# Weights laid out in contiguous runs, and buffers of their own for the first two tiles, in a hybrid decoder layer on eight cores

### Which function is being tuned?

```python
def mixer_inputs(x, norm_g, w_in, b_gate):
    p = einsum('btd,dc->btc', rmsnorm(x, norm_g), w_in)      # w_in 1024 x 2568
    u, q, k, v, o, gates = split(p)                           # 5 x 512 columns, 8 gates
...
def block(...):
    u, q, k, v, o, ig, lf = mixer_inputs(x, norm1, w_in, b_gate)
    pool_out = pool_mix(concat(pool_ctx, u), pos, w_pool, pool_scale)
    h, mstate = run_mlstm(q, k, v, ig, lf)                    # state C, n, m carried along the rows
    x = x + mixer_output(pool_out, h, o, head_gain, w_out)    # w_out 1024 x 1024
    x = x + channel_mixer(x, norm2, w_up, w_down)             # square(relu(x w_up)) w_down, 1024 x 4096 x 1024
    return x, u_ext[:, -15:], mstate
y = rmsnorm(block(...), norm_f)
```

### What was edited?

The host lays every large weight out so that each partition reads one run of 4096 float32 values per transfer, where before a transfer read runs of 512 or 1024 values. w_in becomes five blocks with a buffer and a key each, loaded in the order wo, wk, wv, wq, wu; the gate columns get a small buffer `wg` of their own. The second and third position (1 and 2) get a third and fourth set of per-tile buffers, which lie where w_up's blocks 2 and 3 will be; these two blocks are loaded after the first two tiles have left. The scheduler's estimates follow (rate 360e3, 128 descriptors a transfer), some loads of x and small tensors wait for other weights than before, and the DRAM-to-DRAM copy of `pool_s` moves behind. The edits that only rename a weight's key, or that index a buffer by `ix(pos)` in place of `pos % 2`, are cut.

```diff
-    SW_RATE = 320e3
+    SW_RATE = 360e3
...
-    w_in = din("w_in", [D, INC])
+    w_in = din("w_in", [5, 128, 4096])
...
-        wuq = sb("wuq", [128, 8, 1024], BF16); wkv = sb("wkv", [128, 8, 1024], BF16)
...
-        wo = sb("wo", [128, 8 * GO + 96], BF16)
...
+        GW = 36
+        wu, wq, wk, wv, wo = [sb(nm, [128, 8, 512], BF16) for nm in ('wu', 'wq', 'wk', 'wv', 'wo')]
+        wg = sb("wg", [128, 8 * GW + 96], BF16)
...
+        eo = [t_off["wup2"][0]]
...
+        for i in (2, 3):
+            xnT.append(se("xnT%d" % i, [128, 8, 128], BF16)); qT.append(se("qT%d" % i, [128, 4, 128], BF16))
+            kT.append(se("kT%d" % i, [128, 4, 128], BF16)); vt.append(se("vt%d" % i, [128, 4, 130], BF16))
+            og.append(se("og%d" % i, [128, 512])); zt.append(se("zt%d" % i, [128, 4, 128], BF16))
+            rows.append(se("rows%d" % i, [4, 5, 128])); tt.append(se("tt%d" % i, [4, 128]))
+            cols.append(se("cols%d" % i, [128, 24])); interBs.append(se("interB%d" % i, [128, 4, 128]))
+            R3.append(se("R3%d" % i, [68, 128]))
+
+        def ix(pos):
+            return 1 + pos if 1 <= pos <= 2 else pos % 2
...
-        def wblk2(t, c0, key, prio):
-            for h2 in range(2):
-                DMA(prio, 'pool', t[:, 4 * h2:4 * h2 + 4, :], w_in.rearrange("(k p) c -> p k c", p=128)[:, 4 * h2:4 * h2 + 4, c0:c0 + 1024],
-                    [], ['%s%d' % (key, h2)], 'L%s%d' % (key, h2), 2048e3)
-        wblk(wo3, 2048, 512, 'wo', 1)
-        wblk2(wkv, 1024, 'wkv', 2)
-        wblk2(wuq, 0, 'wuq', 4)
+        flat = lambda t: t.rearrange("p k c -> p (k c)")
+
+        for i, (t, key, blk) in enumerate(((wo, 'wo', 4), (wk, 'wk', 2), (wv, 'wv', 3), (wq, 'wq', 1), (wu, 'wu', 0))):
+            DMA(1 + i, 'pool', flat(t[:, :, :]), w_in[blk], [], [key], 'L' + key, 2048e3, 128)
...
-        DMA(20, 'sp', wps[:], w_pool[:, :, :], ['wkv1'], ['wps'], 'wps', 256e3)
+        DMA(20, 'sp', wps[:], w_pool[:, :, :], ['wq'], ['wps'], 'wps', 256e3)
...
-        DMA(2000, 'sp', pool_s[:, 0:11, :], spool[:, 4:15, :], ['wup31'], ['o_pool_s'], 'pool_s', 360e3)
...
+        def wup(blks):
+            for blk in blks:
+                for h2 in range(2):
+                    DMA(50 + blk, 'pool', flat(w_up_sb[blk][:, 4 * h2:4 * h2 + 4, :]), w_up[2 * blk + h2],
+                        [], ['wup%d%d' % (blk, h2)], 'Lwup%d%d' % (blk, h2), 2048e3, 128)
+        wup((0, 1))
...
         def gates(pr, X, xk, n, mark=()):
             b = bank('A')
-            P(pr, [mm(B[b][:, 0:n], wo[:, k * GO + 512:k * GO + 640], X[:, k, 0:n], k == 0, k == 7) for k in range(8)],
-              [xk, 'wog', 'wo'], [bk(b)] + list(mark), 8 * mm_cost(n))
+            P(pr, [mm(B[b][:, 0:n], wg[:, k * GW:k * GW + 128], X[:, k, 0:n], k == 0, k == 7) for k in range(8)],
+              [xk, 'wg'], [bk(b)] + list(mark), 8 * mm_cost(n))
...
-        XAFTER = {2: ['wkv0'], 3: ['wuq0'], 4: ['wout0']}
+        XAFTER = {2: ['wo'], 3: ['wk'], 4: ['wq']}
...
             mid(pos)
             tail(pos - 1, pos, 100 * pos + TAIL)
+            if pos == 2:
+                wup((2, 3))
...
+        DMA(2000, 'sp', pool_s[:, 0:11, :], spool[:, 4:15, :], ['nk8'], ['o_pool_s'], 'pool_s', 360e3)
...
-            DMA(1650 + u, 'pool', t[:], w_dn_v[:, 4 * u:4 * u + 4, :], ['wdn%d' % (u - 2)] if u > 1 else [], ['wdn%d' % u], 'Lwdn%d' % u, 2048e3)
+            DMA(1650 + u, 'pool', flat(t[:, :, :]), w_down[u], ['wdn%d' % (u - 2)] if u > 1 else [], ['wdn%d' % u], 'Lwdn%d' % u, 2048e3, 128)
...
+        "w_in": f(f(w_in).reshape(8, 128, INC)[:, :, 0:2560].reshape(8, 128, 5, 512).transpose(2, 1, 0, 3).reshape(5, 128, 4096)),
```

More of the change, by code:

```diff
@@ L367, in build @@
     early = din("early", [128, 128]); gcols = din("gcols", [128, 20]); rowin = din("rowin", [4, 18])
-    w_in = din("w_in", [D, INC])
+    w_in = din("w_in", [5, 128, 4096])
     w_pool = din("w_pool", [128, 4, 128])
-    head_gain = din("head_gain", [512]); w_out = din("w_out", [D, D])
-    w_up = din("w_up", [D, DFF]); w_down = din("w_down", [DFF, D]); norm_f = din("norm_f", [D])
+    head_gain = din("head_gain", [512]); w_out = din("w_out", [2, 128, 4096])
+    w_up = din("w_up", [8, 128, 4096]); w_down = din("w_down", [8, 128, 4096]); norm_f = din("norm_f", [D])
     yp = dout("yp", [SEQ, D]); ys = dout("ys", [64, D])
@@ L447, in gtt @@
             return lambda: nc.gpsimd.tensor_tensor(out=out, in0=in0, in1=in1, op=op)
-        GO = 548
-        wuq = sb("wuq", [128, 8, 1024], BF16); wkv = sb("wkv", [128, 8, 1024], BF16)
-        del pl.span["wuq"], pl.span["wkv"]
-        for nm in ('wuq', 'wkv'):
-            for h2 in range(2):
-                pl.place('%s%d' % (nm, h2), t_off[nm][0] + 8192 * h2, t_off[nm][0] + 8192 * h2 + 8192)
-        WUQ = ['wuq0', 'wuq1']; WKV = ['wkv0', 'wkv1']
-        wu = wuq[:, :, 0:512]; wq = wuq[:, :, 512:1024]; wk = wkv[:, :, 0:512]; wv = wkv[:, :, 512:1024]
-        wo = sb("wo", [128, 8 * GO + 96], BF16)
-        wo3 = wo[:, 0:8 * GO].rearrange("p (k c) -> p k c", c=GO)
+        GW = 36
+        wu, wq, wk, wv, wo = [sb(nm, [128, 8, 512], BF16) for nm in ('wu', 'wq', 'wk', 'wv', 'wo')]
+        wg = sb("wg", [128, 8 * GW + 96], BF16)
+        wg3 = wg[:, 0:8 * GW].rearrange("p (k c) -> p k c", c=GW)
         w_out_sb = sb("w_out_sb", [128, 8, D], BF16)
@@ L523, in build, with se @@
         mix_end = base[0]
+        eo = [t_off["wup2"][0]]
+        def se(name, shape, dt=F32):
+            n = 4 if dt == F32 else 2
+            for s in shape[1:]:
+                n *= s
+            off = eo[0]
+            eo[0] = off + ((n + 31) // 32) * 32
+            assert eo[0] <= t_off["wup3"][0] + 16384
+            return sb(name, shape, dt, at=off)
+        for i in (2, 3):
[7 more added lines that the diff above has]
+            return 1 + pos if 1 <= pos <= 2 else pos % 2
         a0 = t_off["ast0"][0]
@@ L548, in build @@
         pl.split('xt0', 'xt0m')
-        pl.place('wog', *pl.span['wo'])
-        pl.split('wo', 'wog')
         DMA(0, 'sp', xt[0][64:80, :], meta[:, :], [], ['xt0m'], 'meta', 64e3)
@@ L564, in build @@
         asel(0, ident_bf[:], [[-1, 128]], ALU.is_equal, 0, 1, 'ident_bf', 0.3)
-        memset(0, wo3[:, :, 512:GO], 0.0, 'wog', 0.3)
-        memset(0, wo[:, 8 * GO:8 * GO + 96], 0.0, 'wog', 0.2, R=['wog'])
-        for i in range(2):
+        memset(0, wg[:], 0.0, 'wg', 0.3)
+        for i in range(4):
             memset(0, R3[i][:], 0.0, 'R3%d' % i, 0.2)
-        def wblk(t, c0, n, key, prio):
-            DMA(prio, 'pool', t[:, :, 0:n], w_in.rearrange("(k p) c -> p k c", p=128)[:, :, c0:c0 + n], [], [key], 'L' + key, 1024 * n * 4, 1024)
-        def wblk2(t, c0, key, prio):
-            for h2 in range(2):
-                DMA(prio, 'pool', t[:, 4 * h2:4 * h2 + 4, :], w_in.rearrange("(k p) c -> p k c", p=128)[:, 4 * h2:4 * h2 + 4, c0:c0 + 1024],
-                    [], ['%s%d' % (key, h2)], 'L%s%d' % (key, h2), 2048e3)
-        wblk(wo3, 2048, 512, 'wo', 1)
-        wblk2(wkv, 1024, 'wkv', 2)
-        wblk2(wuq, 0, 'wuq', 4)
+        flat = lambda t: t.rearrange("p k c -> p (k c)")
+        for i, (t, key, blk) in enumerate(((wo, 'wo', 4), (wk, 'wk', 2), (wv, 'wv', 3), (wq, 'wq', 1), (wu, 'wu', 0))):
+            DMA(1 + i, 'pool', flat(t[:, :, :]), w_in[blk], [], [key], 'L' + key, 2048e3, 128)
         memset(6, ident_f[:], 1.0, 'ident_f', 0.3)
@@ L608, in build @@
             G(20, gtt(ap, ap, ident_f[0:64, 0:64], ALU.subtract), ['bandu', 'ident_f'], ['bandu'], 0.3)
-        DMA(20, 'sp', wps[:], w_pool[:, :, :], ['wkv1'], ['wps'], 'wps', 256e3)
+        DMA(20, 'sp', wps[:], w_pool[:, :, :], ['wq'], ['wps'], 'wps', 256e3)
         G(20, lambda: nc.gpsimd.tensor_copy(out=w_pool_sb[:], in_=wps[:]), ['wps'], ['w_pool_sb'], 1.0)
-        DMA(21, 'sp', hgB[:], head_gain.partition_broadcast(128), ['wkv1'], ['hgB'], 'hgB', 256e3)
-        DMA(22, 'sp', spt0[:], spool.rearrange("j i c -> (j i) c")[0:128, :], ['wuq0'], ['spt0'], 'spt0', 256e3)
-        DMA(22, 'sp', spt1[:], spool.rearrange("j i c -> (j i) c")[128:240, :], ['wuq0'], ['spt1'], 'spt1', 230e3)
-        DMA(2000, 'sp', pool_s[:, 0:11, :], spool[:, 4:15, :], ['wup31'], ['o_pool_s'], 'pool_s', 360e3)
-        V(1, vcp(wo3[:, :, 512:516], gates_f[:, :, 0:4]), ['earl', 'wog'], ['wog'], 0.2)
-        V(1, vcp(wo3[:, :, 544:548], gates_f[:, :, 4:8]), ['earl', 'wog'], ['wog'], 0.2)
+        DMA(21, 'sp', hgB[:], head_gain.partition_broadcast(128), ['wq'], ['hgB'], 'hgB', 256e3)
+        DMA(22, 'sp', spt0[:], spool.rearrange("j i c -> (j i) c")[0:128, :], ['wu'], ['spt0'], 'spt0', 256e3)
+        DMA(22, 'sp', spt1[:], spool.rearrange("j i c -> (j i) c")[128:240, :], ['wu'], ['spt1'], 'spt1', 230e3)
+        V(1, vcp(wg3[:, :, 0:4], gates_f[:, :, 0:4]), ['earl', 'wg'], ['wg'], 0.2)
+        V(1, vcp(wg3[:, :, 32:36], gates_f[:, :, 4:8]), ['earl', 'wg'], ['wg'], 0.2)
         for h2 in range(2):
@@ L621, in build @@
             pl.place(key, o0, o0 + 8192)
```

(55 more changed lines are left out.)

### What did one profiled run look like?

How to read it: one execution, slowest core, us unless ns; L and a number is a source line. 1 busy time by engine, 2 the same in 40 slices (tenths; PEclk the granted TensorE clock), 3 DMA queues, 4 the chain that set the end, 5 groups by cost and what they waited for, 6 DMA issues and landing times.

```text
span 828.4 us, 16541 instructions; the slowest of 8 cores (819.3 to 828.4 us)
## 1 busy us (share of the span) xinstructions
PE 756.6 (91%) x6614; PEld 528.8 (64%) x6667; DVE 431.4 (52%) x952; ACT 364.4 (44%) x867; POOL 158.9 (19%) x234
## 2 busy tenths in 40 slices
PE   1849687989899999999999979999999999999996
PEld 1538466677769867777878867767844444444442
DVE  1616685857774878688774566513324233331211
ACT  3515765567764677768575356412311010110101
POOL 8314223331233131122223200100001010000000
PEclk9869898999999999999999999999999999999999
DMA  9999996352632242222114995994266646353411
GB/s 154 177 167 185 160 200 129 64 104 59 135 78 90 63 98 89 67 90 101 67 40 117 183 185 158 267 209 99 73 191 228 234 150 245 135 202 128 178 52 51
DMA packets 42923, 111.87 MB, mean 135 GB/s; under 512 B 3515, under 2 KB 7871, under 8 KB 40782
## 3 DMA queue, kind: packets, MB, share of 16 engines
q1 hardware_dynamic: 23198, 67.55, 26.7%
q0 software_dynamic: 14960, 26.22, 21.9%
q10 hardware_dynamic: 4688, 17.04, 5.7%
HBM read 97.72 MB, written 39.65 MB: 166 GB/s over the span
## 4 chain that ended last, share of the span: by engine, by line
PE 66%; DMA 18%; DVE 7%; ACT 4%; issue 2%; POOL 1%; another core or an unknown queue 1%; DVEq 0%; POOLq 0%; SPq 0%; ACTq 0%
PE B L427 64%; DMA wuq<-w_in 6%; DMA aTd<-ast 4%; DMA wdn<-w_down 2%; DMA xdn<-w_down 2%; PE B L430 2%; DMA C0b<-sC 2%; DMA interB<-mrd 1%; ACT xn L424 1%; DVE rows L679 1%; DVE mixh L436 1%; DVE xt L433 1%; DVE ast L433 1%; DMA mrd<-tt 1%
## 5 line engine op out<-in xcount | busy, mean ns | idle before, releaser
L427 PE MATMUL B<-xn2T,wup 128*128 128x256 bf16 (+1 forms) x2304 | 247.2, 265 | 3.5 <-ACT rr L424 1.2
L427 PEld LDWEIGHTS B<-xn2T,wup 128*128 128x128 bf16 x2304 | 204.7, 98 | 28.4 <-ACT rr L424 1.5
L427 PE MATMUL B<-wdn,aTl 128*128 128x512 bf16 (+1 forms) x930 | 209.1, 379 | 2.2 <-DMA xdn<-w_down 0.9
L427 PEld LDWEIGHTS B<-wdn,aTl 128*128 128x128 bf16 (+1 forms) x952 | 93.0, 99 | 110.9 <-DMA xdn<-w_down 0.9
L433 DVE TENSOR_TENSOR ast<-rr 128x512 bf16<-128x512 f32 x132 | 97.0, 735 | 94.1 <-ACT rr L424 70.3
L424 ACT ACTIVATE rr<-B 128x512 f32<-128x512 f32 x132 | 78.2, 592 | 115.2 <-PE B L427 89.3
L433 DVE TENSOR_TENSOR xt<-xt,B 128x512 f32<-128x512 f32 (+1 forms) x68 | 46.4, 682 | 157.3 <-PE B L427 157.2
L424 ACT ACTIVATE junk<-xt 128x1024 bf16<-128x1024 f32 (+1 forms) x17 | 18.0, 1057 | 197.0 <-DVE xt L433 197.0
L427 PE MATMUL B<-xnT,wuq 128*128 128x128 bf16 (+2 forms) x1088 | 68.6, 224 | 16.2 <-DMA wuq<-w_in 11.0
L427 PEld LDWEIGHTS B<-xnT,wuq 128*128 128x128 bf16 x1088 | 65.0, 102 | 19.1 <-DMA wuq<-w_in 11.2
L427 PE MATMUL B<-w_out_sb,mixT 128*128 128x512 bf16 (+1 forms) x258 | 59.5, 379 | 3.2 <-ACT R L424 1.8
(11 more groups left out here) (190 smaller groups left out, 888.9 us busy)
## 6 DMA issues: line engine op xcount, KB each, us to landing
aTd<-ast SPq DMA_DIRECT2D x32, 512.0 KB, 4.1
aTl<-aTd SPq DMA_DIRECT2D x16, 1024.0 KB, 6.3
xt<-xp SPq DMA_DIRECT2D x16, 512.0 KB, 5.3
wup<-w_up POOLq DMA_DIRECT2D x8, 1024.0 KB, 54.5
x2d<-xt SPq DMA_DIRECT2D x16, 512.0 KB, 4.2
xt<-x2d SPq DMA_DIRECT2D x16, 512.0 KB, 4.2
yp<-xt ACTq DMA_DIRECT2D x16, 512.0 KB, 3.5
wdn<-w_down POOLq DMA_DIRECT2D x7, 1024.0 KB, 17.0
```

Source lines behind the costliest of these rows:

```text
L427: return lambda: nc.tensor.matmul(out, lhsT=lhsT, rhs=rhs, start=start, stop=stop)
```

### How fast was the old version?

| | us |
|---|---|
| median of 3 runs | 829.77 (829.67 to 831.74) |
| profiled execution, its own time | 829.47 |
| profiled execution, span of the slowest core | 828.4 |
| spans of all cores | 819.3 to 828.4 |
| TensorE (PE) busy in the span | 756.6 (91%) |
| VectorE (DVE), ScalarE (ACT), GpSimd (POOL) busy | 431.4, 364.4, 158.9 |

### What happened to the run time?

New time over old: 1.030, so slower.

The kernel became slower: 854.9 us (852.1 to 858.5, 4 runs) against 830.8 us before; the ratio is 1.030, with an interval of 1.024 to 1.035. The profiled execution took 858.5 us, with a span of 857.4 us on its slowest core. Executions in which the cores of one die ran at a lower granted clock, which the kernel before and some others show now and then, are left out of every comparison.

A forecast was written before the change was run, and what follows sets the result against it. TensorE bounds the kernel as a whole (756.6 us busy), but not its start, where weights end last. Sum: 829.8 - 9 (weight waits) - 1 (clock) - 4 (Cf) + 2 (late w_up) = 817.8, about 818 us, range 806 to 830 us.

The forecast's parts named there:

- The weights' waits: At the start, TensorE waits 6.4 us for wo and 11.0 us for wuq; of these 17.4 us, 9 us come off.
- The low clock: At the start, granted clock 0.66 of full speed from 40 to 60 us; fewer idle stretches save about 1 us.
- Four tiles under way: After the start, more tiles under way hide 4 of the 5.2 us that TensorE waits for Cf.
- the late half of w_up: w_up's last half can start only when the first two tiles have left its place; 2 us charged.
- The way to the other side: w_up's last half lands after 132 us, C0b's loads behind it, the MLP's first half waits: 836 us; slower 0.15.

### Why was the prediction wrong?

The forecast was 818 us (806 to 830), a gain of 12 us; measured were 854.9 us.

**The main cause of the loss** is the length of the weights' runs. One run of 4096 values per partition makes packets that occupy a DMA engine for 0.71 us each, where runs of mostly 1024 values took 0.21. The loads on the other queue wait correspondingly: the 480 KB of pooling state needed 36.4 us instead of 10.5, the norm's gains 18.9 instead of 7.4, and TensorE stood 25.1 and 10.3 us for them. With the same instructions in the same order and runs of 1024 values the kernel took 836.5 us instead of 854.9, and, with the scheduler's old estimates in both, 817.4 instead of 851.2; by the ratios to before that is 15 and 35 us. The loads of the pooling state took 11.4 instead of 36.4 us in the first pair and 21.6 instead of 41.9 in the second. The Trainium skill, in "DMA: Bandwidth & Descriptors", section "Queues, rings and completion order", says that each DMA engine goes round its queues and switches only at packet boundaries. This case's traces agree: while the pooling state was on its way, the two queues moved 705 and 705 packets in the changed kernel, 692 and 693 with two runs of 2048 values, and 563 and 558 with four of 1024. How many turns the load needs is not fixed: it took 51 to 59 packet times of the weights in these three kernels, and 100 in the kernel of 817.4 us, where a further 256 KB load stood ahead of it.

**The weights' waits, 9 us off.** The forecast took the two waits of TensorE for weights, 17.4 us, and kept half of them, because the DMA engines were full. Both waits vanished, and the last block landed at 43.9 us instead of 52.2. Little of that became time: by 60 us TensorE had worked 32.1 us instead of 29.0, since the wait of 10.3 us for the gains had come in between.

**The step that failed** is the sum's silent assumption that loads which are not weights stay as quick as they were; the term for them is missing, and it measured 25.1 us of waiting for the pooling state alone. The forecast noted that the DMA engines had no free time, and that the change lengthens the runs, but priced only the weights. On full engines the one queue gained in part what the other lost: from 20 to 80 us the weights' queue moved 8.51 MB instead of 7.50, the other 2.56 instead of 3.02. The loads on that other queue were the ones TensorE needed next, and its program order let nothing pass in front of them.

**The low clock, 1 us off.** The forecast expected fewer idle stretches and so a gain of 1 us; it went the other way. After the empty stretch from 60 to 80 us the granted clock was 0.72 from 80 to 100 us (before: 0.96), and the pooling matmuls took 421 ns there instead of 275.

**Four tiles under way: 4 us off for the wait behind Cf, and 2 us on for the late half of w_up.** The mechanism is not borne out. The wait for Cf did fall from 5.2 to 0.2 us in the changed kernel, but with the extra buffers undone it was no longer than 0.2 us either, so they are not shown to be what hid it. With runs of 1024 values and the old estimates, four tiles took 817.4 us and two sets of buffers about 830 (ratios 0.984 and 1.001 to the kernel before): 1.8%, some 14 us, with the late loads of w_up already in it. That gain does not lie at the start: up to 200 us TensorE stood idle for 36.2 us with four tiles and 35.9 with two sets (45.5 before; medians of the cores), and from 200 to 600 us for 8.2 and 16.9 (8.2 before). Both kernels use the same two sets of buffers by then; why the order laid out with four tiles loses less there was not isolated.

**The way to the other side.** The forecast named w_up's last half, issued behind the first tiles, as the danger, with 836 us. It is not what slowed the kernel: with the buffers undone, w_up loaded whole and the long runs kept it took 858.4 us (one execution). In the changed kernel that half was indeed issued at 103 to 119 us, but in the kernel of 817.4 us it was issued at 85 to 100 us and harmed nothing that can be seen.

That 817.4 us is close to the 818 us of the forecast is partly chance: it is a kernel without the long runs and without the new estimates. Its gain does sit where the forecast put it, in the first 200 us, where TensorE idles 9.3 us less than before; but two sets of buffers gain as much there, so blocks by use and the moved loads are enough for it. How the gain divides among the terms of the sum no run shows.

**What stays open.** From 500 to 600 us the changed kernel's cores are busy for 90.1 to 94.0 us, where they were 98.9 to 100.0 before. TensorE's waits there are for rr (4.1 us), Pt (3.1 us) and mixh (2.8 us). No run isolated this loss; with runs of 1024 values and the same order most of it was not seen (117.3 us busy of the 120 from 500 to 620 on the slowest core, 111.4 in the changed kernel).

### What carries over to other kernels?

Where two DMA queues share full engines, as here, a longer run in the bulk queue can be paid for by the loads of the other: before lengthening runs, list what lands on the other queue in the same stretch and who waits for it, and either load that ahead of the bulk or keep the bulk's runs short. When a static order is laid out from estimates of transfers, change the estimates only with the descriptors that really arise: with 128 told and 512 true, GpSimd stood 39.4 us in its issues. Undo a bundled change in parts and in pairs: one part here, the long runs, cost 15 to 35 us and hid what the rest is worth with estimates that fit, 1.6% or some 13 us. A total that stays the same can hide two changes as well: the kernel with runs of 1024 values, the old estimates and two sets of buffers took as long as the one before, but gained 9.6 us of TensorE's idle time in the first 200 us and lost 8.7 later.

### What did the runs show of the hardware?

The weights' transfer of 8 KB runs (as written) did not raise the total much: the DMA engines moved 186 GB/s from 20 to 80 us, against 177 before (11.14 and 10.60 MB in 60 us). Its price was latency on the other queue: by the packet times, four runs of 2 KB occupy an engine for 0.84 us (4 x 0.21) and one of 8 KB for 0.71, and the total rose by only 5% (11.14 / 10.60), but each turn of the queue beside it stands behind a packet 3.4 times as long (0.71 / 0.21).

Where both queues had work, the DMA engines served them in equal numbers of packets: 705 and 705 from 44.4 to 80.8 us in the changed kernel, though a packet of weights was of 8 KB and one of the other queue mostly of 2 KB (5.14 and 1.44 MB).

GpSimd seems to stop in the issue of a transfer when many descriptors are outstanding, as worked out from its idle times in three kernels with the same order: with four runs per partition, 512 descriptors a transfer, nine transfers had gone out by 26 us and the next two followed some 6 us apart; with two runs or one, 256 or 128 descriptors, all eleven were out by 27 us without a stop. That it is the number of descriptors, and how many are too many, no run isolated.
